# One step of a hybrid decoder: the first prompt tile goes alone through the cross attention's output projection and its first three expert heads

## The chip, the cores and the metric

The kernel runs on one core of one Trainium2 chip. The metric is the device time of one execution in microseconds (us); the figure given is the median of several runs. The trace is one profiled execution of the same program. The engines are TensorE (PE; its weight loads are PEld), VectorE (DVE), ScalarE (ACT), GpSimd (POOL) and SyncE (SP), which issues most of the loads. All loads, those of GpSimd too, run on the core's 16 DMA engines.

## The reference

One layer of a decoder for 256 prompt rows and 8 x 4 sample rows of width 1024, all in float32:

```python
pa, pb, pc, pd = jnp.split(rmsnorm(xp, norm_g[l, 0]) @ w_in[l], IN_SPLITS, axis=-1)
ya, yb, yc, yd = ...                       # four mixers
xp = xp + merge_groups(ya, yb, yc, yd, out_g[l], w_out[l])
xp = xp + cross_attend(rmsnorm(xp, norm_g[l, 1]), ca_wq[l], ca_wo[l], mk, mv)
xp = xp + peer_ffn(rmsnorm(xp, norm_g[l, 2]), peer_wq[l], peer_keys[l], peer_u[l], peer_v[l])
```

and the same for the sample rows with their caches. The change touches the last two lines. cross_attend ends in the projection by ca_wo. peer_ffn is a retrieval of experts: for each row and each of 8 heads, a query (a block of peer_wq), scores against 2 x 128 keys, the 16 best of the 256 sums of the best 16 + 16, and then

```python
act = jax.nn.gelu(jnp.einsum('pd,phkd->phk', xt, u_tab[e_idx]))
out = jnp.einsum('phk,phkd->pd', gate * act, v_tab[e_idx])
```

so each row reads 8 x 16 = 128 expert rows of u and of v, 4 KB each. For 288 rows, with those of the samples spread over 128 partitions, that is 18 rounds of 16 gathers with 128 rows of 8 KB (u and v side by side), 302 MB in all.

## The kernel before, in words

The 288 rows are three tiles: tile 0 (prompt rows 0 to 127), tile 1 (128 to 255) and tile 2 (the 32 sample rows). The weights pass through a ring of three buffers W in blocks of 256 columns (1 MB). A block is loaded by `load_block` on SP (L549) when TensorE has finished the block three places ahead of it. The table `BLOCKS` gives the blocks' order, and who takes them: "A" is tiles 1 and 2, "B" is tile 0, "all" is all three. Blocks of w_out and ca_wo are of form "T": one unit of eight matmuls for each tile (L718, for tile 2 the four-way L714), which VectorE adds to the residual stream X1 (L2028; tile 2 goes into PART, L2030, and is folded by a matmul, L1115). Blocks of ca_wq and peer_wq are of form "F": two units whose columns are the rows of all their tiles (L710), which ScalarE copies out (L1347). Each matmul in the code is a pair in the trace.

Every engine walks through one list, `ORDER`, and does its own part of each stage. There is no scheduler: what stands there is the order of each engine's instructions. Before the change the end of the list is: the projections for the cross attention; `scross_k` (sample scores against the memory keys, L1182), `cross` (prompt attention, L1146 to L1168) and `scross_v` (sample values, L1200, and their transposes, L1208); ca_wo for tiles 1 and 2 (O_A, four blocks) and for tile 0 (O_B, two blocks); the statistics (`stat`: Square and Sqrt on ScalarE, L1517 and L1519, scaling on VectorE, L2054) and transposes (`norm`, L1128, copied out at L1528) of tiles 1 and 2; the first head's query and scores (L1238); the two other blocks for tile 0, with the choice of the first head (`first`, MAX8 and its like from L2106, indices at L2162) between their adds; heads 1 and 2; tile 0's norm; and the second head's choice.

Then come 18 rounds, one for a head of a tile, in the order of tiles 1, 0, 2. In a round each of 16 rows k goes through: a gather on GpSimd (L2283); a dot product with XN on VectorE (L2193); Gelu, a product and a scaled diagonal dg on ScalarE (L1591, L1595, L1600); and two matmuls on TensorE that add the expert row to the output (L1255). In rounds 0 to 6 TensorE also multiplies the remaining peer_wq blocks, one or two products a row, and scores them at the round's end. VectorE chooses the experts of round it + 2 between the dot products of round it. The gathers of the first eight rounds use a ring of eight slots `near`, so gather n waits until TensorE has used row n - 8. The first of them waits for "dve_cx ys", the last write of `scross_out`'s copies (before: of `scross_v`'s), because `near` lies over buffers of the cross attention.

## Time and profile before

| what | value |
|---|---|
| median of 3 runs | 1208.12 us (1206.63 to 1209.36) |
| profiled execution | 1210.43 us |
| its span, first to last instruction | 1208.6 us |
| TensorE busy | 1057.2 us, 87% |
| VectorE busy | 667.2 us, 55% |
| ScalarE busy | 447.3 us, 37% |
| GpSimd busy | 392.1 us, 32% |
| bytes moved | 404.92 MB, mean 335 GB/s |
| chain of waits, by engine | PE 55%, DMA 29%, ACT 8%, DVE 3% |

The page's shares are means over very different stages. Up to about 475 us the kernel computes the mixers and the attention; from there on it is rounds. A stretch has to be read by itself: its busy times, the rate of the DMA engines and the clock that TensorE was granted (1.00 is 2.4 GHz, 0.50 is 1.2 GHz).

### The profile page before, as it was taken

Reading aid. Unit: us, or ns where it says so; the run is one execution under the profiler, and the core shown is the slowest. Engines: PE = TensorE matmul, PEld = TensorE weight load, DVE = VectorE, ACT = ScalarE, POOL = GpSimd, SP = SyncE. Lnnn points to the kernel's source line nnn. Section 1 sums busy time; section 2 is a strip of 40 time slices with the busy share of each in tenths; the row PEclk is TensorE's granted clock in tenths of the full one; section 3 lists DMA queues with packets and bytes.
Section 4 is the critical chain, followed back from the end, with each engine's and each line's share of the span. In section 5 each row is a group of like instructions: output and inputs, shape, how many; then the busy total and the mean of one; then the engine's idle time right before and its main releaser. Section 6 shows DMA issues by size and latency. Waiting matters only on the chain.

```text
span 1208.6 us, 13385 instructions
## 1 busy us (share of the span) xinstructions
PE 1057.2 (87%) x4626; PEld 594.3 (49%) x4626; DVE 667.2 (55%) x1716; ACT 447.3 (37%) x1269; POOL 392.1 (32%) x382
## 2 busy tenths in 40 slices
PE   7999999899899997999999898887778778877776
PEld 5778876675697675544454454322223222222111
DVE  2462236456411338666576667676767676666554
ACT  3232220234122223444443445345434443444343
POOL 0510004650000002534453354463444344444430
PEclk9999999899999998999999999999999999999989
DMA  9431242833996779999999999999999999999994
GB/s 350 159 105 36 70 128 70 303 130 120 357 399 260 317 238 361 428 425 427 426 428 426 427 427 426 428 425 426 427 426 427 427 426 428 425 428 426 427 427 185
DMA packets 62499, 404.92 MB, mean 335 GB/s; under 512 B 8608, under 2 KB 11616, under 8 KB 15968
## 3 DMA queue, kind: packets, MB, share of 16 engines
q0 software_dynamic: 43520, 306.24, 60.4%
q1 hardware_dynamic: 16320, 95.63, 20.8%
q10 hardware_dynamic: 2592, 2.20, 0.5%
q8 instruction: 36, 0.59, 0.2%
q14 instruction: 31, 0.25, 0.1%
HBM read 398.10 MB, written 5.42 MB: 334 GB/s over the span
## 4 chain that ended last, share of the span: by engine, by line
PE 55%; DMA 29%; ACT 8%; DVE 3%; POOL 2%; issue 2%; SPq 0%; ACTq 0%; POOLq 0%; DVEq 0%
PE ps L1255 19%; DMA near<-peer_uv,idx 18%; PE ps L710 14%; DMA far<-peer_uv,idx 9%; PE ps L718 8%; PE ps L839 2%; ACT dg L1600 1%; PE ps L1238 1%; ACT L1580 1%; ACT L1591 1%; DMA W<-w_in 1%; DVE near L2193 1%; DMA W<-w_out 1%; ACT wv L1595 1%; DMA W<-ca_wq 1%
## 5 line engine op out<-in xcount | busy, mean ns | idle before, releaser
L1255 PE MATMUL ps<-near,dg 128*128 128x512 f32 (+1 forms) x896 | 438.0, 615 | 81.6 <-ACT dg L1600 81.6
L2283 POOL DMA_INDIRECT near<-peer_uv,idx x224 | 252.4, 1127 | 408.1 <-PE ps L1255 297.2
L2193 DVE CUSTOM_DVE_ANT_0 near<-near,XN 128x1024 f32<-128x1024 f32 x206 | 252.1, 1224 | 137.0 <-DMA near<-peer_uv,idx 136.2
L1255 PEld LDWEIGHTS ps<-near,dg 128*128 128x128 f32 (+1 forms) x896 | 156.8, 187 | 296.2 <-ACT dg L1600 160.4
L1591 ACT ACTIVATE gl<-act 128x1 f32<-128x1 f32 x288 | 58.1, 202 | 325.6 <-DVE act L2193 325.3
L710 PE MATMUL ps<-xT,W 128*128 128x288 f32 (+2 forms) x832 | 172.5, 344 | 3.7 <-ACT xT L1528 1.6
L710 PEld LDWEIGHTS ps<-xT,W 128*128 128x128 f32 x832 | 133.4, 191 | 71.7 <-issue 57.3
L1255 PE MATMUL ps<-far,dg 128*128 128x512 f32 (+1 forms) x256 | 125.7, 623 | 30.4 <-ACT dg L1600 30.4
L1600 ACT ACTIVATE dg<-const,wv 128x128 f32<-128x128 f32 (+1 forms) x288 | 113.1, 393 | 9.4
L1255 PEld LDWEIGHTS ps<-far,dg 128*128 128x128 f32 (+1 forms) x256 | 40.9, 175 | 114.1 <-ACT dg L1600 72.7
L2283 POOL DMA_INDIRECT far<-peer_uv,idx x64 | 68.1, 1065 | 82.5 <-PE ps L1255 75.2
L1595 ACT ACTIVATE wv<-gl,gn 128x1 f32<-128x1 f32 x288 | 84.9, 295 | 10.4
L2193 DVE CUSTOM_DVE_ANT_0 far<-far,XN 128x1024 f32<-128x1024 f32 x50 | 61.3, 1225 | 41.4 <-DMA far<-peer_uv,idx 41.4
L718 PE MATMUL ps<-W,YT 128*128 128x256 f32 x256 | 59.4, 385 | 3.3 <-DMA W<-w_out 1.6
L718 PEld LDWEIGHTS ps<-W,YT 128*128 128x128 f32 x256 | 47.3, 190 | 16.1 <-issue 5.9
L2236 POOL TENSOR_TENSOR AB<-TOK,const 32x1024 f32<-32x1024 f32 x1 | 1.9, 1886 | 121.3 <-ACT U0n L1416 121.3
L718 PE MATMUL ps<-W,xmT 128*128 128x256 f32 x128 | 34.5, 412 | 0.0
L2193 DVE CUSTOM_DVE_ANT_0 near<-near,gr 128x1024 f32<-128x1024 f32 x18 | 22.0, 1224 | 20.5 <-DMA near<-peer_uv,idx 20.5
L2224 POOL DMA_INDIRECT lfg<-lf_pool,idx x16 | 18.7, 1169 | 43.1 <-DVE idx L1694 38.6
L710 PE MATMUL ps<-xmT,W 128*128 128x256 f32 x128 | 32.4, 392 | 0.0
L2106 DVE MAX8 ts<-SA 128x8 f32<-128x128 f32 x18 | 5.3, 292 | 43.7 <-ACT SA L1574 43.7
L718 PEld LDWEIGHTS ps<-W,xmT 128*128 128x128 f32 x128 | 24.8, 203 | 5.4 <-issue 1.7
(411 smaller groups left out, 1128.2 us busy)
## 6 DMA issues: line engine op xcount, KB each, us to landing
W<-peer_wq SPq DMA_DIRECT2D x11, 1024.0 KB, 7.6
W<-w_in SPq DMA_DIRECT2D x10, 1024.0 KB, 4.8
W<-w_out SPq DMA_DIRECT2D x8, 1024.0 KB, 6.6
MR<-mk_s SPq DMA_DIRECT2D x8, 1024.0 KB, 9.5
W<-ca_wq SPq DMA_DIRECT2D x8, 1024.0 KB, 7.8
MR<-mv_s SPq DMA_DIRECT2D x8, 1024.0 KB, 10.8
W<-ca_wo SPq DMA_DIRECT2D x8, 1024.0 KB, 7.2
W<-ca_wk SPq DMA_DIRECT2D x4, 1024.0 KB, 5.0
```

Of the source, the lines that this page charges most:

```text
L710: ins = mm(PS[:, u % 2, 0:hi - lo], w[:, cc:cc + nn], a[:, k, lo:hi], start=first, stop=last)
L718: ins = mm(PS[0:m, u % 2, 0:nn], a[:, k, t0:t0 + m], w[:, 0:nn], start=first, stop=last)
L839: ins = mm(PS[0:m, bank, i * m:(i + 1) * m], lhs(i), rhs(i), start=True, stop=True)
L1238: ins = mm(ps[:, a:a + NK], qP(2 * h + c)[:, t0:t0 + m], keys[:, 2 * h + c, :], start=True, stop=True, skip_group_check=t == 2)
L1255: ins = mm(PS[0:m, 2 + 2 * t + half, :], dg[:, n % DGS, 0:m], row(n)[:, D + half * 512:D + (half + 1) * 512], start=False, stop=False, ski ...
L1580: A(M["ge"][:, par, :], M["bs"][:, par, :], ACT.Exp, bias=M["gs"][:, par:par + 1], accum_out=M["gs"][:, 2 + par:3 + par]).then_inc(*inc("a ...
L1591: A(M["gl"][:, par, col_k], M["act"][:, par, col_k], ACT.Gelu).then_inc(*inc("act_gl", n))
L1595: A(M["wv"][:, par, col_k], M["gl"][:, par, col_k], ACT.Copy, scale=M["gn"][:, par, col_k])\
L1600: A(dg[:, n % DGS, 0:m], ident if t < 2 else cst("groupsum"), ACT.Copy, scale=M["wv"][:, par, col_k])\
L2193: V.tensor_tensor_reduce(out=u, in0=u, in1=x, scale=1.0, scalar=0.0, op0=ALU.mult, op1=ALU.add, accum_out=M["act"][:, par, k:k + 1]).then_ ...
L2224: G.indirect_dma_start(M["lfg"][:, i, :], None, io["lf_pool"], bass.IndirectOffsetOnAxis(ap=M["idx"][:, i:i + 1], axis=0)).then_inc(S.sem( ...
L2283: G.indirect_dma_start(row(n), None, io["peer_uv"], bass.IndirectOffsetOnAxis(ap=M["idx3"][:, it % 3, k:k + 1], axis=0))\
```

## The change

The second output projection is that by ca_wo. Its eight loads (four blocks, twice) stay eight, but the two passes are split in another way: "first" is tile 1 alone, "rest" is tiles 2 and 0. Between the two stand tile 1's norm and the first three heads of peer_wq for tile 1 alone; for tiles 2 and 0 these three blocks come last ("rest", rounds 5 and 6), with 160 columns instead of the 128 of tile 0 alone.

In `ORDER`, `scross_v` becomes three stages: `scross_v 0` behind the statistics of tile 1, `scross_v 1` behind its norm, and `scross_out` (the transposes and "ys") behind the third head. The choice of the second head is cut into pieces between the adds of "rest" (`second`). Statistics and norm of tiles 2 and 0 move into round 0: Square, Sqrt and scaling behind rows 1 and 2, transposes and copies behind rows 4 and 5; the products of round 0 then stand two to a row in rows 6 to 11 and one to a row after that (`steps_of`). On SP, MK and MV (memory keys and values, 1 MB each) are loaded later, keys ahead of all ca_wo blocks instead of behind three, and the sample rows (gr) behind all of them but ahead of the last eight peer_wq blocks. Some buffers get other places (PART, keys, SA, MR), and the normed tiles another order in xT (`LATE`). GpSimd's code is not changed.

```diff
@@ -50,13 +50,11 @@
     + blocks("ca_wk", "F", "mem", range(4)) + blocks("ca_wv", "T", "mem", range(4))
     + blocks("w_out", "T", "A", range(4)) + blocks("w_out", "T", "B", range(4))
     + blocks("ca_wq", "F", "A", range(4)) + blocks("ca_wq", "F", "B", range(4))
-    + blocks("ca_wo", "T", "A", range(4)) + blocks("ca_wo", "T", "B", range(2))
-    + blocks("peer_wq", "F", "A", range(1)) + blocks("ca_wo", "T", "B", range(2, 4))
-    + blocks("peer_wq", "F", "A", range(1, 3)) + blocks("peer_wq", "F", "all", range(3, 8))
-    + blocks("peer_wq", "F", "B", range(3))
+    + blocks("ca_wo", "T", "first", range(4)) + blocks("peer_wq", "F", "first", range(3)) + blocks("ca_wo", "T", "rest", range(4))
+    + blocks("peer_wq", "F", "all", range(3, 8)) + blocks("peer_wq", "F", "rest", range(3))
 )
-OUT_A, OUT_B, Q_A, Q_B, O_A, O_B, O_C, H_B = 20, 24, 28, 32, 36, 40, 43, 52
-HEAD_A = (42, 45, 46, 47, 48, 49, 50, 51)
+OUT_A, OUT_B, Q_A, Q_B, O_A, O_B, H_B = 20, 24, 28, 32, 36, 43, 52
+HEAD_A = (40, 41, 42, 47, 48, 49, 50, 51)
 RING = 3
 RAW = 2
 GAP = 3
@@ -70,8 +68,9 @@
 TBV, TLF, TCV, TDV, TW = 0, 256, 260, 516, 772
 
 
-COLS_OF = {"all": (0, N), "A": (P, N), "B": (0, P), "mem": (0, MEM)}
-TILES_OF = {"all": (0, 1, 2), "A": (1, 2), "B": (0,), "mem": (0, 1)}
+COLS_OF = {"all": (0, N), "A": (P, N), "B": (0, P), "mem": (0, MEM), "first": (0, P), "rest": (P, N)}
+TILES_OF = {"all": (0, 1, 2), "A": (1, 2), "B": (0,), "mem": (0, 1), "first": (1,), "rest": (2, 0)}
+LATE = {1: 0, 2: P, 0: P + TS}
 ROUND = (1, 0, 2)
 GA, GB = (P, N), (0, P)
@@ -102,7 +101,7 @@
 
 def added(i, t):
 
-    b = {1: (OUT_A + 3, O_A + 3), 0: (OUT_B + 3, O_C + 1), 2: (OUT_A + 3, O_A + 3)}[t][i]
+    b = {1: (OUT_A + 3, O_A + 3), 0: (OUT_B + 3, O_B + 3), 2: (OUT_A + 3, O_B + 3)}[t][i]
     return EVAC[[u for u in range(LAST[b - 1], LAST[b]) if UNITS[u][3] == t][0]][1]
...
@@ -433,12 +435,11 @@
...
+        + [("scross_k", None), ("cross", None)] + [("lin", O_A + i) for i in range(4)]
+        + [("stat", (1, 1)), ("scross_v", 0), ("norm", (1, (1,))), ("scross_v", 1), ("lin", HEAD_A[0]), ("score", (0, "A")),
...
+    def steps_of(it, k):
+
+        if it == 0:
+            return range(0) if k < 6 else range(2 * k - 12, 2 * k - 10) if k < 12 else range(k, k + 1)
+        return range(len(work(it)) * k, len(work(it)) * (k + 1))
...
-        sp.dma_start(MK[:], io["o_memk"]).then_inc(S.sem("mk_in"), 16)
-        sp.dma_start(MV[:], io["o_memv"].rearrange("(k p) n -> p k n", p=P)).then_inc(S.sem("mv_in"), 16)
...
+            if i == 0:
+                sp.wait_ge(*at("dve_gn", (2, GB)))
+                sp.dma_start(MK[:], io["o_memk"]).then_inc(S.sem("mk_in"), 16)
+                sp.dma_start(MV[:], io["o_memv"].rearrange("(k p) n -> p k n", p=P)).then_inc(S.sem("mv_in"), 16)
...
-        for b in range(O_A, O_A + 3):
-            load_block(b)
-        sp.wait_ge(*at("dve_cx", "ys"))
         sp.dma_start(keys[:], io["keysT"]).then_inc(S.sem("keys_in"), 16)
-        for b in range(O_A + 3, O_C + 2):
+        for b in range(O_A, O_B + 4):
             load_block(b)
         sp.wait_ge(*at("dve_nx", (1, 2)))
         for g in range(4):
             sp.dma_start(gr[32 * g:32 * g + 32, 0, :], XN[0:TS, 2, :]).then_inc(S.sem("xs_in"), 16)
-        for b in range(O_C + 2, len(BLOCKS)):
+        for b in range(O_B + 4, len(BLOCKS)):
             load_block(b)
         for t in ROUND:
             t0, m = TILES[t]
@@ -731,8 +737,6 @@
...
                     pe.wait_ge(*at("dve_gn", (g, GA)))
-            elif b == O_A:
...
             elif b == O_A:
+                pe.wait_ge(*at("dve_cx", ("o", len(CUNITS) - 1)))
+            elif b == O_B:
...
                 pe.wait_ge(*at("dve_nx", (i, t)))
+                if i == 1 and t == 2:
+                    pe.wait_ge(*at("act_s", ("A", 2)))
                 for half in range(2):
                     bank = 2 + 2 * t + half
                     for j in range(4):
                         k = 4 * half + j
                         ins = tr(PS[:, bank, j * P:j * P + m], XN[0:m, t, k * P:(k + 1) * P], ident[0:m, 0:m])
                     ins.then_inc(*inc("pe_nx", (i, t, half)))
-            if tiles != (1,):
+            if tiles != (1,) or i == 1:
                 pe.wait_ge(*at("act_nx", (i, tiles[-1], 1)))
 
         def cross():
...
+        def scross_v(j):
+
+            if j == 0:
...
-            ahead((O_A, KC))
+        def scross_out():
+
             for j in range(2):
                 pe.wait_ge(*at("act_cx", ("ox", j)))
+            pe.wait_ge(*at("act_s", ("A", 2)))
...
-            tiles = (1, 2) if who == "A" and h < 3 else (1, 2, 0) if who == "A" else (0,)
+            tiles = (2, 0) if who == "B" else (1,) if h < 3 else (1, 2, 0)
...
-                for x in range(len(blocks) * k, len(blocks) * (k + 1)):
+                if it == 0 and k in (4, 5):
+                    norm((1, ((2,), (0,))[k - 4]))
+                for x in steps_of(it, k) if blocks else ():
                     product(LAST[blocks[0] - 1] + x // KC, x % KC)
...
                     .then_inc(*inc("act_dg", n))
+                if it == 0 and k in (1, 2):
+                    stat_x((1, (2, 0)[k - 1]))
+                if it == 0 and k in (4, 5):
+                    norm((1, ((2,), (0,))[k - 4]))
                 blocks = work(it)
-                step = KC // max(1, len(blocks))
+                step = KC // max(1, len(blocks)) if it else 10
                 if blocks and k and k % step == 0:
                     u = LAST[blocks[0] - 1] + k // step - 1
                     evacuate_units(u, u + 1)
...
 
-            if n == 0:
-                link(V.memset(gs[:], 0.0))
-            for i, _ in enumerate(topk(n)):
-                if n == 0 and i in (5, 10):
-                    add_units(O_C + i // 10)
-            if n:
-                shares(0)
+            link(V.memset(gs[:], 0.0))
+            for _ in topk(n):
+                pass
+
+        choice = topk(1)
+
+        def second(steps):
+
+            for _ in range(steps):
+                next(choice, None)
 
         def rounds(it):
 
                 next(later, None)
+                if it == 0 and k in (1, 2):
+                    stat_x((1, (2, 0)[k - 1]))
                 if k == 13 and it + 1 < NIT:
                     shares(it + 1)
                 if k == 13 and it in (HEADS, 2 * HEADS):
@@ -2212,7 +2234,7 @@
```

TensorE, between the end of the prompt's cross attention and the first head's scores. Before (MR and PTy are the sample values, W with YT is ca_wo, MK with const the transposes of the sample output):

```order
L1168 MATMUL ps<-PTx,MV 128x128 x8
L1191 MATMUL ps<-const,SSx 128x128 x2
L1200 MATMUL ps<-MR,PTy 32x512 x32
L718 MATMUL ps<-W,YT 128x256 x8
L1208 MATMUL ps<-const,MK 128x128 x16
L714 MATMUL ps<-W,YT 32x256 x8
```

After (W with xT is a peer_wq block, keys with qPb the scores):

```order
L1176 MATMUL ps<-PTx,MV 128x128 x8
L724 MATMUL ps<-W,YT 128x256 x32
L1199 MATMUL ps<-const,SSx 128x128 x2
L1207 MATMUL ps<-MR,PTy 32x512 x16
L1136 MATMUL ps<-const,XN 128x128 x8
L1207 MATMUL ps<-MR,PTy 32x512 x16
L716 MATMUL ps<-xT,W 128x128 x16
L1248 MATMUL ps<-keys,qPb 128x128 x2
```

The sample values moved from ahead of ca_wo to behind its four blocks, in two halves around the norm, and the transposes are gone from this place.

SP, from the values of the sample memory on. Before:

```order
L620 DMA MR<-mv_s 128x2048 x8
L549 DMA W<-ca_wo 128x2048 x3
L624 DMA keys<-keysT 128x2048
L549 DMA W<-ca_wo 128x2048 x3
L549 DMA W<-peer_wq 128x2048
L549 DMA W<-ca_wo 128x2048 x2
L629 DMA gr<-XN 32x1024 x4
L549 DMA W<-peer_wq 128x2048 x10
```

After:

```order
L629 DMA MR<-mv_s 128x2048 x8
L630 DMA keys<-keysT 128x2048
L556 DMA W<-ca_wo 128x2048 x4
L556 DMA W<-peer_wq 128x2048 x3
L556 DMA W<-ca_wo 128x2048 x4
L635 DMA gr<-XN 32x1024 x4
L556 DMA W<-peer_wq 128x2048 x8
```

Ahead of the first ca_wo block stand nine loads instead of eight, and the last eight peer_wq blocks stand behind the load that waits for the sample tile's norm.

ScalarE, at the start of round 0 (gl, wv and dg are one row). Before, after the gate of the first head the rows follow each other:

```order
L1580 ACT_TABLE_LOAD
L1580 ACTIVATE ge,gs<-bs,gs 128x16
L1591 ACT_TABLE_LOAD
L1591 ACTIVATE gl<-act 128x1
L1595 ACTIVATE wv<-gl,gn 128x1
L1600 ACTIVATE dg<-const,wv 128x128
```

After, from row 1 on (XN is the Square, softx the Sqrt):

```order
L1604 ACTIVATE gl<-act 128x1
L1608 ACTIVATE wv<-gl,gn 128x1
L1613 ACTIVATE dg<-const,wv 128x128
L1529 ACTIVATE XN,softx<-X_127 32x1024
L1531 ACT_TABLE_LOAD
L1531 ACTIVATE softx<-softx,const 32x1
L1604 ACT_TABLE_LOAD
L1604 ACTIVATE gl<-act 128x1
L1608 ACTIVATE wv<-gl,gn 128x1
L1613 ACTIVATE dg<-const,wv 128x128
L1529 ACTIVATE XN,softx<-X_127 128x1024
L1531 ACT_TABLE_LOAD
```

Square and Sqrt of tile 2 now stand behind row 1 and those of tile 0 behind row 2, each with a table load ahead of the Sqrt and one ahead of the next Gelu.

## Rows read from the trace of the kernel before

**Rows 1.** Busy time by stretch: engines (instructions), granted clock, DMA share, GB/s.
```profile
481.75:1180.00 698.25, 592.41 (x1448) 247.06 (x1446) 456.90 (x1156) 310.34 (x935) 312.50 (x280) 0.98 1.01 427
1180.00:1208.60 28.60, 17.13 (x36) 3.22 (x36) 11.29 (x18) 9.57 (x30) 0.00 (x0) 0.97 0.42 172
```
**Rows 2.** Timeline of VectorE near the end: start us, duration us, instruction, idle before.
```profile
1195.46 1.23 DVE L2193 CUSTOM_DVE_ANT_0 far<-far,gr 128x1024 f32<-128x1024 f32 x1 [1.26 <-DMA far<-peer_uv,idx]
```
**Rows 3.** Timeline of GpSimd: gathers 0, 8 and 24.
```profile
460.33 1.47 POOL L2283 DMA_INDIRECT near<-peer_uv,idx  x1 [99.71 <-DVE idx L2162]
...
481.75 0.94 POOL L2283 DMA_INDIRECT near<-peer_uv,idx  x1 [11.24 <-PE ps L1255]
...
524.51 1.28 POOL L2283 DMA_INDIRECT near<-peer_uv,idx  x1 [7.97 <-PE ps L1255]
```
**Rows 4.** Timeline of SP's queue around the first output projection.
```profile
305.03 0.44 SPq L608 DMA_DIRECT2D MV<-o_memv  x1
308.30 16.32 SPq L549 DMA_DIRECT2D W<-w_out  x4
```
**Rows 5.** Timeline of TensorE between 319 and 472 us.
```profile
319.51 3.72 PE L718 MATMUL ps<-W,YT 128*128 128x256 f32 x16 [1.61 <-DMA W<-w_out]
...
374.30 3.84 PE L710 MATMUL ps<-xT,W 128*128 128x128 f32 x32 [1.07 <-DMA W<-ca_wq]
...
404.03 7.07 PE L1200 MATMUL ps<-MR,PTy 128*32 128x512 f32 x64 [0.47 <-ACT PTy L1556]
411.04 3.72 PE L718 MATMUL ps<-W,YT 128*128 128x256 f32 x16
414.59 1.91 PE L1208 MATMUL ps<-const,MK 128*128 128x128 f32 x16
417.01 1.07 PE L714 MATMUL ps<-W,YT 128*32 128x256 f32 x16 [0.51 <-DVE YT L1969]
...
435.62 1.90 PE L1115 MATMUL ps<-hX,const 128*32 128x512 f32 x4
...
469.67 1.98 PE L1217 MATMUL ps<-X,const 128*128 128x512 f32 x4
```
**Rows 6.** Busy time by stretch while mv_s and three ca_wo blocks land.
```profile
382.50:411.25 28.75, 27.55 (x239) 19.03 (x232) 11.09 (x35) 8.87 (x29) 0.00 (x0) 1.00 0.97 400
```
**Rows 7.** Timeline of TensorE at the start of round 0.
```profile
477.72 3.75 PE L1255 MATMUL ps<-near,dg 128*128 128x512 f32 x4 [5.20 <-ACT dg L1600]
...
484.83 1.88 PE L1255 MATMUL ps<-near,dg 128*128 128x512 f32 x4
486.55 0.65 PE L710 MATMUL ps<-xT,W 128*128 128x288 f32 x2
```
**Rows 8.** Busy time by stretch at the start of round 0.
```profile
477.50:480.00 2.50, 2.28 (x3) 1.18 (x4) 2.50 (x11) 0.97 (x4) 0.00 (x0) 0.50 1.00 423
```
**Rows 9.** Timeline of ScalarE: tile 1's statistics and the copies of its norm.
```profile
431.53 1.06 ACT L1517 ACTIVATE XN<-X 128x1024 f32<-128x1024 f32 x1 [19.33 <-DVE X L2028]
...
432.69 1.28 ACT L1519 ACT_TABLE_LOAD   x1
433.99 0.29 ACT L1519 ACTIVATE softx<-softx,const 128x1 f32<-128x1 f32 x1
...
440.19 1.05 ACT L1528 ACTIVATE xT<-ps 128x512 f32<-128x512 f32 x2
```
**Rows 10.** Timeline of VectorE: scaling, first choice, first dot product.
```profile
434.52 1.29 DVE L2054 SCALAR_TENSOR_TENSOR XN<-X,softx,gr 128x1024 f32<-128x1024 f32 x1
...
450.45 0.29 DVE L2106 MAX8 ts<-SA 128x8 f32<-128x128 f32 x1 [7.91 <-ACT SA L1574]
...
459.38 0.17 DVE L2162 SCALAR_TENSOR_TENSOR idx<-ef 128x16 uint32<-128x16 f32 x1
...
475.30 1.22 DVE L2193 CUSTOM_DVE_ANT_0 near<-near,XN 128x1024 f32<-128x1024 f32 x1
```
**Rows 11.** Loads issued between 513 and 700 us: count, KB, median us to landing.
```profile
W<-peer_wq SPq DMA_DIRECT2D x5, 1024.0 KB, 8.9
```

More of the change, by code:

```diff
@@ L352, in sbuf_map @@
     put("near", NEAR, 2 * D)
-    put("keys", 16, NK)
-    put("SA", NIT, 2, NK)
     put("dg", DGS, P)
@@ L370, in sbuf_map @@
     put("gs", 16)
-    assert at[0] <= nc.sbuf_usable_end, at[0]
+    assert at[0] <= places["QX"], at[0]
+    at[0] = places["QX"]
+    put("keys", 16, NK)
+    put("SA", NIT, 2, NK)
+    assert at[0] <= places["PTx"], at[0]
     at[0] = places["xT"]
@@ L1633, in _ @@
             "gsum": gsum, "stat": stat_x, "norm": norm, "cross": cross, "scross_k": scross_k,
-            "scross_v": scross_v, "score": score, "first": lambda i: gate(0) if i else None, "rounds": rounds, "finish": finish}
+            "scross_v": scross_v, "score": score, "weights": lambda: gate(0), "rounds": rounds, "finish": finish}
         follow(STAGES)
@@ L2214, in _ @@
             "sgu": sgu, "gscale": gscale, "part": part, "stat": stat_x, "cross": cross, "scross_k": scross_k,
-            "scross_v": scross_v, "first": first, "rounds": rounds, "finish": finish}
+            "scross_out": scross_out, "first": first, "second": second, "weights": lambda: shares(0), "rounds": rounds, "finish": finish}
         follow(STAGES)
```

77 lines of the change are left out of this document (36 added, 41 removed).

## The prediction

> **What bounds the kernel now.** I read the busy time by stretch first, then the end, then the gathers' issues, then the engines between 374 and 525 us. From 481.75 us to 1180 us the DMA engines are busy all the time and move 427 GB/s, while TensorE (592 of 698 us) and VectorE (457) are not full [rows 1]. At the end VectorE still idles 1.26 us before a dot product, and the transfer is named as what it waited for [rows 2]. So after 481.75 us two things set the end: how many bytes are left for the DMA engines, and how long they have nothing to do. What was left in this run is 698.25 x 427 GB/s + 28.6 x 172 GB/s = 303.1 MB [rows 1]. The unit is one block or one gather of 128 rows of 8 KB, 1.0486 MB; at 427 GB/s that is 2.456 us.
>
> GpSimd issues gathers 0 to 7 from 460.33 us on, gather 8 only at 481.75 us when TensorE gives a slot back, and gather 24, the first that a row of round 1 pays for, at 524.51 us [rows 3]. Between gathers 8 and 24 lie 42.8 us; 16 gathers and one block are 17 units, 41.8 us. In round 0 the engines free slots just as fast as the DMA engines fill them, with hardly a microsecond to spare. That is where I look for the change's effect.
>
> **The path to round 0.** X is the moment when the first tile's last ca_wo unit leaves TensorE.
>
> Two blocks, MK and MV, were issued just ahead of the fourth w_out block [rows 4], for which TensorE then waited 1.61 us [rows 5]. They move behind; the bytes up to the cross attention stay the same, so I take 1.6 us earlier from here on (bounds 0 and 3).
>
> In the old order TensorE left the cross attention at about 403.2 us (the 404.03 row less its wait and the small transposes) and did 7.07 us of sample values while ca_wo landed [rows 5]. Now ca_wo is first, and its first block stands tenth behind eight mv_s loads and keys. The old queue moved eleven blocks between 382.5 and 411.25 us (28.75 us at 400 GB/s, 2.61 us each) [rows 6]; the tenth is in at 382.5 - 1.6 + 26.1 = 407.0. TensorE is free at 401.6, so it idles 5.4 us. The old kernel shows what follows such a gap: after 5.20 us idle, two pairs of row and projection products take 7.1 us (477.72 to 484.83) instead of the later 2 x 2.2, at a granted clock of 0.50, that is 1.2 GHz [rows 7, 8]. That costs 2.7 us. A unit of 128 tokens takes 3.7 us [rows 5]: X = 407.0 + 2.7 + 4 x 3.7 = 424.5.
>
> From X: an add (0.5, an estimate), Square, table load and Sqrt from 431.53 to 434.28 (2.75) [rows 9]. The sample values now wait for a ScalarE copy that stands behind these: 0.4, then a half of the 7.07 (3.5). Norm transposes and their copies, 2.1, for which TensorE now waits; the other half, 3.5; a projection block of 128 columns, 3.84 [rows 5]; evacuation, score and copy, 1.5 by estimate. Top-k starts at X + 18.1. It took 450.45 to 459.55, with two adds in it that go (0.8): 8.3 [rows 10]. The indices stand at X + 26.4. But GpSimd's first gather still waits for "ys", which moves behind the third head. TensorE does two more heads (5.1 each, to X + 28.0), waits 0.4, transposes 1.91 [rows 5]: gather 0 leaves at about X + 31.6 = 456.1, 4 us earlier than before, not 9.
>
> TensorE goes on: residual 2.0, four blocks of 3.7 + 1.0 (the 32-row unit), the fold 1.9 [rows 5]; then VectorE's add and the last step of the second choice, 2.4 by estimate. First dot product: X + 30.3 + 2.0 + 18.8 + 1.9 + 2.4 = X + 55.4 = 479.9, against 475.30 [rows 10]: 4.6 later. Gather 8 follows as before 6.45 us behind it, at 486.4.
>
> **What is left at gather 8.** SP waits for the sample tile's norm ahead of the last eight peer_wq blocks, and this norm is now made in round 0. So blocks 47 to 49, requested ahead of round 0 until now, are still to come: 280 gathers and 8 blocks instead of 280 and 5, plus 0.5 MB of sample rows. Before, some 2.5 MB of older requests were in flight (303.1 less 285 units, 1.2 MB of outputs and about 0.5 of instructions, by the page). Now nothing is, as the eight rows have 30 us to land in. 3 x 1.0486 + 0.5 - 2.5 = 1.1 MB, 2.6 us more.
>
> **Round 0**, from the first dot product D. Rows 0 and 1 go as before. After dot product 1 VectorE waits for the sample tile's statistics: ScalarE ends row 1 at D + 3.9, Square to Sqrt 2.75 [rows 9], reciprocal and scaling 1.5 [rows 10]: dot product 2 starts at D + 8.2, and with the other tile's statistics dot product 3 at D + 14.8 (1.2 + 1.0 + 2.75 + 1.5 later). Row 3 reaches TensorE at D + 17.2; in the old run the fourth row was there by about D + 12. Behind that gap row 3 runs at half clock, 3.4; row 4, 1.7; transposes and copies for the sample tile, 1.3; row 5 with its diagonal, 2.8; the same for the other tile, 2.1; a diagonal, 1.1: row 6 starts at D + 29.6. Rows 6 to 11 carry two products each, 1.72 + 2 x 0.48 (a product's 0.65 less its overlap) [rows 7]: 16.1. ScalarE's two table loads and its evacuation at row 10 add some 2. Rows 12 to 15, 2.2 each: D + 56.5. From there to gather 24 the old run needs 8.9 us (the 7.97 us of idle and the 0.94 us issue ahead of it) [rows 3]: D + 65.4, that is 59.0 us behind gather 8. The DMA engines have 16 gathers and blocks 47 to 50 to move, 20 units, 49.1 us. They stand idle for 9.9 us.
>
> Then they start from an empty queue, for which I put 2 us (between 0 and 3). In rounds 1 to 5 TensorE's pace equals the DMA engines' as it did, so what is lost stays lost.
>
> The Trainium skill (ScalarE: Activation LUTs, What ACT_TABLE_LOAD costs) says that each switch to another table set costs a load of about 1.28 us and a drain of about 1.38 us, and this speaks against the change: it puts two Sqrt among the Gelu, four switches. The trace agrees with the load, 1.28 us, and shows no drain: the load starts within 0.2 us of the Square's end [rows 9]. By the page's figure the sum would be 5.5 us more, an estimate; I go by the row.
>
> **Sum.** 4.6 + 2.6 + 9.9 + 2 = 19.1 us. The profiled execution took 1210.43 us, so it would take 1229.5; the median shown is 1208.12, which gives 1227.2 us.
>
> At nothing: the projection's weights, in two passes as before (eight blocks, in another split); three blocks of 128 instead of 160 columns, some 2 us of TensorE, taken into the 3.84; the last three blocks with 160 columns instead of 128, behind gathers in rounds 5 and 6, where TensorE has no product in most rows afterwards (without that cover, 2 us); the new places in memory. The last ca_wo block is requested some 9.4 us ahead of its use and blocks among gathers landed in 8.9 [rows 11]; if it is late, 1 to 5 us.
>
> Bounds: clock 0 to 5; wait for ca_wo 0 to 8; idle in round 0 0 to 15; the rest as named. The lower ends of the idle, the clock and the start-up together give 19.1 - 9.9 - 2.7 - 2 = 4.5; the upper ones some 28.
>
> **Rivals.**
> (a) Eight landed rows bridge round 0: VectorE and ScalarE catch up after the statistics, and gathers 8 to 23 go out no more slowly than they land. For it: 8 rows are 20 us of transfer. Against: they lie in slots, and no gather can be issued before TensorE has used one. 19.1 - 9.9 - 2 = 7.2: 1215.
> (b) Faster: TensorE's waits ahead of round 0 vanish. If ca_wo is there by 402, TensorE keeps its clock and the sample values need not wait for the statistics, then 5.4 (the wait), 2.7 (the clock), 3.3 (the statistics) and 1.2 (the norm's copies), 12.6 us, go from the path, the first dot product comes at 467.3 instead of 475.3, and with (a) this is -8.0 + 2.6 = -5.4: 1203. It decides for faster once the first dot product is ahead of about 472. For it: TensorE has about as much to do as before. Against: the queue's order, and ScalarE's.
> (c) The last ca_wo block falls behind the eight gathers: 12 us on top, 1239. Against: rows 11.
> (d) Nothing shows: the two shifts cancel, 1208.
>
> **Chances.** Forecast 0.70, (a) 0.12, (b) 0.10, (c) 0.04, (d) 0.04. The forecast's own range is 1219 to 1235 (clock and round 0, each half-way to its bounds). For 8 in 10 I go down to 1211, which takes in (a), and leave (b), (d) and most of (c) out. A difference of less than 0.2% (2.4 us) can't be told from none: faster 0.10, same 0.05, slower 0.85.
>
> **What would show it.** TensorE idle for about 5 us ahead of the first ca_wo product and slow behind it; first gather near 456; first dot product near 480; VectorE waiting twice for ScalarE in round 0, some 4 us each; gather 24 some 59 us behind gather 8; GB/s below 400 between 480 and 545 and back at 427 from there. I am wrong if the DMA engines show no gap in round 0, if the first dot product comes ahead of 475, or if rounds 1 to 5 make up what round 0 lost.

## The result, and the profile after

The changed kernel took 1235.84 us (median of 4 runs, 1227.84 to 1239.88) against 1208.74 for the kernel before on the same chip: a ratio of 1.0187, 95% interval 1.0152 to 1.0221. In a second session it was 1.0163 (1.0125 to 1.0201). By these ratios it is slower by 20 to 23 us, where 19.1 were forecast. All runs here are of the fast state; in the first session the medians lie further apart (27.1 us) than the ratio says, in the second 20.4 us. The first session's median also lies 0.8 us above the forecast's own range of 1219 to 1235; the second's, 1231.54, lies in it. The profiled execution of the changed kernel took 1234.58 us, its span is 1232.8.

The stretch between gather 8 and gather 24 says most of it in one line a kernel. Busy time by stretch, first before, then after (columns as in [rows 1]):

```profile
481.75:524.51 42.76, 40.19 (x110) 20.69 (x109) 26.31 (x71) 18.71 (x56) 19.22 (x16) 0.95 1.01 427
```
```profile
492.64:550.35 57.71, 43.44 (x126) 21.91 (x125) 29.47 (x75) 25.00 (x67) 15.65 (x16) 0.94 0.95 361
550.00:1200.00 650.00, 557.83 (x1346) 232.95 (x1345) 428.96 (x1087) 291.69 (x880) 292.93 (x264) 0.97 1.01 425
```

The DMA engines moved 427 GB/s there before and 361 now: 57.71 x 66 / 427 = 8.9 us of full rate are missing. From 550 us on they run at 425, so nothing of that comes back.

From gather 8 to the end, before and then after:

```profile
481.75:1208.60 726.85, 609.54 (x1484) 250.28 (x1482) 468.19 (x1174) 319.91 (x964) 312.50 (x280) 0.98 0.99 417
```
```profile
492.64:1232.80 740.16, 621.54 (x1512) 258.36 (x1510) 471.74 (x1182) 327.56 (x981) 308.58 (x280) 0.97 0.98 411
```

Time times rate is 303.1 MB before and 304.2 after: about 1.1 MB more were left to move at gather 8.

GpSimd's gathers 0, 8 and 24 after, which answer to [rows 3]:

```profile
462.52 0.98 POOL L2305 DMA_INDIRECT near<-peer_uv,idx  x1 [97.75 <-DVE YT L1986]
...
492.64 0.94 POOL L2305 DMA_INDIRECT near<-peer_uv,idx  x1 [20.43 <-PE ps L1265]
...
550.35 1.42 POOL L2305 DMA_INDIRECT near<-peer_uv,idx  x1 [6.30 <-PE ps L1265]
```

TensorE on the way there, which answers to [rows 5, 7]: the sample keys' product (the first work behind the ca_wq blocks), the first ca_wo product, the first half of the sample values, and rows 0, 2, 3, 5, 6 and 11 of round 0:

```profile
383.48 7.11 PE L1190 MATMUL ps<-MR,QX 128*32 128x256 f32 x128 [0.41 <-issue]
...
415.64 16.34 PE L724 MATMUL ps<-W,YT 128*128 128x256 f32 x64 [7.37 <-issue]
...
435.55 3.64 PE L1207 MATMUL ps<-MR,PTy 128*32 128x512 f32 x32 [3.35 <-ACT PTy L1570]
...
488.85 5.23 PE L1265 MATMUL ps<-near,dg 128*128 128x512 f32 x8 [4.37 <-ACT dg L1613]
...
496.66 1.99 PE L1265 MATMUL ps<-near,dg 128*128 128x512 f32 x4 [2.58 <-ACT dg L1613]
502.97 6.70 PE L1265 MATMUL ps<-near,dg 128*128 128x512 f32 x8 [4.32 <-ACT dg L1613]
...
511.58 1.95 PE L1265 MATMUL ps<-near,dg 128*128 128x512 f32 x4 [1.31 <-ACT dg L1613]
...
516.09 1.95 PE L1265 MATMUL ps<-near,dg 128*128 128x512 f32 x4 [1.68 <-ACT dg L1613]
...
531.57 1.98 PE L1265 MATMUL ps<-near,dg 128*128 128x512 f32 x4 [1.80 <-ACT dg L1613]
```

These lines show a 7.37 us hole ahead of ca_wo (the profile names no releaser for it, only "issue"; what it waited for is settled by e_wo below), with a slow clock behind it. The first line below runs from the first mv_s load to the first ca_wo product, the second has the clock (third column from the right: 0.50, that is 1.2 GHz, which answers to [rows 8]):

```profile
387.40:415.64 28.24, 20.14 (x173) 16.73 (x165) 11.09 (x35) 7.39 (x26) 0.00 (x0) 0.96 0.98 403
415.00:420.00 5.00, 4.36 (x10) 3.53 (x11) 0.00 (x0) 0.00 (x0) 0.00 (x0) 0.50 0.72 301
```

In round 0 TensorE waits for a diagonal again and again. VectorE shows why, at dot products 0 to 3:

```profile
486.52 1.22 DVE L2213 CUSTOM_DVE_ANT_0 near<-near,XN 128x1024 f32<-128x1024 f32 x1
...
492.95 0.15 DVE L2070 RECIPROCAL softx<-softx 32x1 f32<-32x1 f32 x1 [2.63 <-ACT softx L1531]
...
494.34 1.27 DVE L2213 CUSTOM_DVE_ANT_0 near<-near,XN 128x1024 f32<-128x1024 f32 x1
...
499.29 0.16 DVE L2070 RECIPROCAL softx<-softx 128x1 f32<-128x1 f32 x1 [3.27 <-ACT softx L1531]
...
500.69 1.22 DVE L2213 CUSTOM_DVE_ANT_0 near<-near,XN 128x1024 f32<-128x1024 f32 x1
```

It waits twice for the statistics. On ScalarE the table loads among them look as in [rows 9]:

```profile
491.12 0.18 ACT L1529 ACTIVATION_READ_ACCUMULATOR XN<-X 32x1 f32 x1
491.33 1.28 ACT L1531 ACT_TABLE_LOAD   x1
492.62 0.29 ACT L1531 ACTIVATE softx<-softx,const 32x1 f32<-32x1 f32 x1
492.93 1.28 ACT L1604 ACT_TABLE_LOAD   x1
```

**How the traces are compared.** Two profiled executions do not start the changed part at the same time. The first of the last two square products of the group norm is work that no edit touches:

```profile
298.45 1.24 PE L1114 MATMUL ps<-SQ,const 128*128 128x288 f32 x4 [0.37 <-ACT SQ L1519]
```
```profile
296.49 1.24 PE L1108 MATMUL ps<-SQ,const 128*128 128x288 f32 x4 [0.37 <-ACT SQ L1507]
```

(after, then before). Over the 14 profiles it starts between 293.73 and 301.30 us. In 13 of them it goes with the granted clock between 180 and 240 us. Busy time by stretch, of the changed kernel's second profile (293.78) and of e_stat (300.07):

```profile
180.00:240.00 60.00, 55.73 (x354) 40.34 (x351) 33.52 (x66) 12.16 (x34) 29.68 (x25) 0.97 0.50 187
```
```profile
180.00:240.00 60.00, 56.59 (x329) 40.67 (x327) 29.60 (x53) 10.29 (x28) 24.57 (x20) 0.86 0.39 142
```

Granted clocks of 0.97 and 0.86 in the same work; at 0.91 the product starts at 296.4 to 298.5, at 0.83 at 301.3. The exception is e_rows, with 1.00 and 297.4, so the clock is not all of it. The table counts every start from that product (S), which takes this part of the spread out of the traces; it stays in the times. "Forecast" is the prediction's times less 296.49. "End" is the span less S. Dot 0 is the first dot product.

| kernel | first ca_wo | gather 0 | dot 0 | gather 8 | gather 24 | end | ratio to before (95%) |
|---|---|---|---|---|---|---|---|
| before | 114.6* | 163.8 | 178.8 | 185.3 | 228.0 | 912.1 | 1 |
| forecast | 110.5 | 159.6 | 183.4 | 189.9 | 248.9 | 931.2 | |
| after | 117.2 | 164.1 | 188.1 | 194.2 | 251.9 | 934.4 | 1.0187 (1.0152-1.0221) |
| after_again | 115.1 | 165.7 | 189.4 | 195.8 | 252.4 | 936.2 | 1.0163 (1.0125-1.0201) |
| e_mk | 112.4 | 162.9 | 186.4 | 192.8 | 248.9 | 931.3 | 1.0170 (1.0130-1.0210) |
| e_wo | 109.6 | 154.2 | 177.7 | 183.9 | 241.4 | 924.1 | 1.0110 (1.0072-1.0148) |
| e_stat | 116.2 | 166.8 | 193.1 | 199.5 | 249.2 | 931.9 | 1.0124 (1.0086-1.0162) |
| e_xs | 115.2 | 163.1 | 186.6 | 193.0 | 249.5 | 936.8 | 1.0224 (1.0198-1.0250) |
| e_evac | 115.1 | 161.7 | 185.1 | 191.4 | 245.3 | 927.8 | 1.0186 (1.0163-1.0209) |
| e_all | 106.2 | 152.5 | 179.1 | 185.5 | 235.0 | 920.8 | 1.0059 (1.0035-1.0083) |
| e_rows | 104.8 | 151.0 | 157.1 | 163.0 | 245.9 | 931.3 | 1.0173 (1.0130-1.0216) |
| e_ctrl | 107.6 | 153.8 | 180.4 | 186.8 | 231.6 | 914.1 | 0.9999 (0.9971-1.0026) |
| e_best | 107.5 | 153.8 | 162.9 | 178.6 | 228.0 | 912.2 | 1.0001 (0.9971-1.0030) |
| e_fin1 | 106.9 | 153.2 | 162.3 | 177.9 | 225.0 | 909.9 | 0.9957 (0.9931-0.9983) |
| e_fin2 | 106.9 | 153.2 | 162.3 | 170.8 | 227.6 | 909.8 | 0.9970 (0.9950-0.9989) |

*In the kernel before the sample values come first, and ca_wo is not waited for.

Some spread is left behind S. The first half of the sample values (L1207 in the changed kernel) takes 3.64 us in after, e_wo and e_evac, 5.2 to 5.3 in e_xs, e_all and from e_rows on, and 6.6 in after_again, e_mk and e_stat; in after_again the granted clock there is 0.54, in after 1.00. No edit aims at that. So runs are best compared at gather 8 with the profile of the changed kernel that has the same clock there.

### The profile page after: what moved, and what is told of

The parts are those of the page before. It is cut to its first block, busy times and chain, and to the rows that moved or that the text cites. A ratio compares the mean times of both kernels' runs of the same rounds, so it can differ in the third digit from the quotient of the medians.

```text
span 1232.8 us, 13389 instructions
## 1 busy us (share of the span) xinstructions
PE 1066.5 (87%) x4626; PEld 599.8 (49%) x4626; DVE 665.1 (54%) x1716; ACT 450.9 (37%) x1273; POOL 387.6 (31%) x382
## 4 chain that ended last, share of the span: by engine, by line
PE 57%; DMA 26%; ACT 9%; DVE 4%; issue 2%; POOL 1%; SPq 1%; ACTq 0%; POOLq 0%; DVEq 0%
PE ps L1265 22%; DMA near<-peer_uv,idx 16%; PE ps L716 14%; PE ps L724 8%; DMA far<-peer_uv,idx 7%; DMA W<-ca_wq 2%; PE ps L845 2%; PE ps L1248 1%; ACT dg L1613 1%; DVE near L2213 1%; ACT L1604 1%; ACT L1593 1%; DMA W<-w_in 1%; ACT wv L1608 1%; DMA W<-ca_wo 1%
## 5 line engine op out<-in xcount | busy, mean ns | idle before, releaser
L1265 PE MATMUL ps<-near,dg 128*128 128x512 f32 (+1 forms) x896 | 444.1, 625 | 81.0 <-ACT dg L1613 80.5
L2305 POOL DMA_INDIRECT near<-peer_uv,idx x224 | 249.7, 1115 | 430.2 <-PE ps L1265 322.9
L1265 PEld LDWEIGHTS ps<-near,dg 128*128 128x128 f32 (+1 forms) x896 | 160.9, 190 | 299.2 <-ACT dg L1613 156.5
L2045 DVE TENSOR_TENSOR X<-X,ps 128x256 f32<-128x256 f32 x16 | 6.7, 421 | 47.4 <-PE ps L724 43.7
```

The source lines that it names most:

```text
L1265: ins = mm(PS[0:m, 2 + 2 * t + half, :], dg[:, n % DGS, 0:m], row(n)[:, D + half * 512:D + (half + 1) * 512], start=False, stop=False, ski ...
L2305: G.indirect_dma_start(row(n), None, io["peer_uv"], bass.IndirectOffsetOnAxis(ap=M["idx3"][:, it % 3, k:k + 1], axis=0))\
```

## The experiments

The theory at their start: the loss is made of four parts, MK and MV among the ca_wq blocks, ca_wo behind mv_s (a wait and a slow clock), the statistics in round 0, and blocks 47 to 49 behind the sample rows. The rivals: what comes earlier only waits in round 0; or round 0 is long for its products, not for the statistics. Edits are shown abridged.

**after_again**, the changed kernel unaltered.

> The changed kernel again, unaltered, as the level the experiments are held against. Its four timed runs lay 12 us apart, those of the kernel before 4 us, and the longer ones had the lower mean granted clock (0.966 and 0.967 at 1237.09 and 1239.88, 0.978 at 1227.84). If the spread is the TensorE clock's, the runs here lie again between 1227 and 1240 with the long ones at the low clock, and the median is 1236 +- 2. If it were chance of one session, all runs lie within 4 us.

Median 1231.54 us, 1229.93 to 1235.21: not 1236 +- 2. The spread is 5 us, between the two alternatives, and the low clocks do not go with the long runs throughout (0.975 at 1234.45). Its profile agrees with the first one within 2.1 us in the table's columns.

**e_mk**

```
-            if i == 0:                       # among the ca_wq blocks
-                sp.dma_start(MK...); sp.dma_start(MV...)
+        sp.dma_start(MK...); sp.dma_start(MV...)   # behind the last ca_wq block
```

> Part of the change undone otherwise: MK and MV are loaded behind the last ca_wq block instead of among them. Theory: among the ca_wq blocks they held the blocks up (TensorE waited 3.6 us for ca_wq blocks in the profile, and scross_k's first product came at 383.48 after 378.55 before, of which 2 us stood before any changed instruction). Then the waits for ca_wq go, gather 8 comes 3 to 4.5 us earlier than 492.64, and the time falls by as much, to 1231 to 1233. Rival (that DMA works at its full rate there and only the order differs, so that the wait moves to the ca_wo blocks behind): the first ca_wo product waits longer than 7.37 us by what was saved, and the time stays at 1236 +- 1.

The sample keys' product starts 80.4 us behind S, against 85.0 and 83.1 in the changed kernel's two profiles. Over all profiles it starts at 83.0 to 85.0 where the two blocks lie among the ca_wq blocks (six profiles), and TensorE waits 3.5 to 3.8 us for ca_wq there; where they lie behind (seven), it starts at 79.5 to 82.3, with waits of 1.1 to 2.1 us. So the blocks do hold the ca_wq stream up, by 2.6 us in the mean. The first ca_wo block is chained behind it and the same hole follows, 7.23 us. This run also was slow in the first half of the sample values, as after_again was (6.57 us):

```profile
429.38 6.55 PE L1206 MATMUL ps<-MR,PTy 128*32 128x512 f32 x32 [3.35 <-ACT PTy L1569]
```

Against after_again, which has the same slow product, the 2.75 us gained at the sample keys are all there at gather 8 (2.96). The ratio, 1.0170, can't tell that from nothing. The mechanism is shown; its worth in time is not.

**e_wo**

```
+        for b in range(O_A, O_A + 3): load_block(b)
         for b in (0, 2, 1, 3, 4, 6, 5, 7):   # mv_s
```

> The first three ca_wo blocks are issued ahead of the mv_s blocks and the keys, as in the kernel before; the rest is the changed kernel. Theory: the 7.37 us in which TensorE waited ahead of the first ca_wo product, and the half clock that followed it (0.50 in 415 to 420), were the price of their place in the queue, and mv_s has time enough. Then that wait is below 1 us, the end of the first tile's projection moves from 432.0 to about 424, gather 8 to 483 to 486, and the time falls by 7 to 9 us to 1227 to 1229. Rival (the balance of the gathers against the DMA rate in round 0 sets the end, and what comes earlier there waits): gather 8 moves as said, but gather 24 stays near 550 and the time falls by under 2 us.

```profile
407.39 14.08 PE L726 MATMUL ps<-W,YT 128*128 128x256 f32 x64 [0.52 <-DVE YT L2093]
```

The hole is gone, and the 64 products take 14.08 us instead of 16.34, together 9.1 us. SP issues the three blocks at 371.53 us, 14 us ahead of its first mv_s load (385.78), which waits for a buffer that the sample keys' product frees. In the changed kernel they stood behind that wait, while the DMA engines moved 4 GB/s (383.48 to 387.40). Gather 8 comes 10.3 and 11.9 us earlier than in the two profiles of the changed kernel, gather 24 10.5 and 11.0: all of it is kept, and the rival that the gain would wait in round 0 falls. In time it is 0.53 to 0.77% (6 to 9 us).

**e_stat**

```
-                if it == 0 and k in (1, 2): stat_x(...)     # ScalarE and VectorE
+  ("lin", O_B + 3), ("stat_a", (1, 0)), ("part", 1), ("stat_a", (1, 2)), ("second", 4),
+  ("stat_d", (1, 0)), ("stat_d", (1, 2))
```

> The statistics of tiles 0 and 2 (ScalarE's Square and Sqrt, VectorE's part) are done ahead of round 0 instead of behind its first and second dot product; the norms stay in it. Theory: in round 0 they hold VectorE's dots back (2.63 and 3.27 us of waiting, dot 2 at D+7.8, dot 3 at D+14.2), the gathers' buffers come free late, and the DMA runs dry (29 GB/s in 490 to 495). Then the first dot comes up to 3 us later, dot 3 at about D+6, gather 24 about 8 to 11 us nearer to gather 8 than the 57.7 now, and the time falls by 5 to 9 us to 1227 to 1231. Rival one (round 0 is long for the norms and the eight products of heads that it carries on TensorE, not for the statistics): gather 24 stays 55 to 58 behind gather 8 and the time stays within 2 us of 1236 or rises by the 3. Rival two (the DMA's own rate in round 0 is lower, 304 to 347 GB/s against 427 later, so that nothing in front of it counts): the same with the gaps gone from VectorE.

The dots run through, and TensorE's first five rows are one train, but it starts later:

```profile
495.49 11.52 PE L1266 MATMUL ps<-near,dg 128*128 128x512 f32 x20 [7.13 <-ACT dg L1614]
```

Gather 8 is 3.7 to 5.3 us later, gather 24 comes 49.7 us behind it instead of 56.6 to 57.7. So the statistics are worth 7 to 8 us of round 0, not the 8 to 11 forecast, and more than half of that is paid ahead of it. In time it is 0.4 to 0.6%, 5 to 8 us. Rival one takes the rest: the two norms (waits of 1.31 and 1.68 us) and ScalarE at row 10, which e_evac and e_ctrl go on to move, and two products a row, which no run takes out.

**e_evac**, **e_xs**, **e_all** and **e_rows** are of one session. e_evac:

```
-                step = ... if it else 10
+                step = ... if it else 12
```

> The changed kernel, with ScalarE's copy of the first unit of head 3 in round 0 behind row 12 instead of row 10. Theory: at row 10 ScalarE stands before that copy until TensorE has made the product (7.75 us of idle time), its two table loads for the gate come behind it, and the diagonal of row 11 is late by 1.80 us on TensorE and the gather behind it by 2.6 (steps of 4.76 instead of 2.2 there). Behind row 12 the gate runs while ScalarE is ahead, the long step goes to 2.2 to 2.7, and gather 24 comes 2 us nearer to gather 8. Rival (the step only moves to row 13): gather 24 stays 56.6 to 57.7 behind gather 8. Either way the time falls by no more than 2.5 us.

Gather 24 is 53.9 us behind gather 8, 2.7 to 3.8 less: the rival falls. (That gather 8 itself is 2.8 to 4.4 us earlier is not the edit's, which lies behind it.) The ratio, 1.0186, shows nothing of it.

**e_xs**

```
-  sample rows' loads ahead of blocks 47 to 54
+  sample rows' loads behind them
```

> The changed kernel, with the loads of the sample rows moved behind all peer_wq blocks on SP's queue, so that blocks 47 to 49 no longer stand behind the wait for the samples' norm. Theory (the prediction's balance at gather 8): their bytes move in the idle 435 to 465 us instead of in round 0, gather 24 and the end come 2.6 to 5 us earlier, 1227 to 1230 us against the unaltered kernel's 1231.5 of the last session. Rival (round 0 is paced by buffers that come free, not by bytes): no load in round 0 is waited for now, so the time stays within 1.5 us of the unaltered kernel's.

Gather 24 stays 56.5 us behind gather 8: the three blocks cost nothing in this round 0. Some 2.2 MB that are no longer left at gather 8 (743.80 us x 406 GB/s = 302.0 MB) only leave the DMA engines more idle: the rate between gathers 8 and 24 is 321 GB/s instead of 361. And the end comes 687.3 us behind gather 24 instead of 682.5 and 683.8. The rows, 0.5 MB from 32 partitions to 32, are now copied at 706 us, among gathers:

```profile
700.00:708.00 8.00, 7.41 (x27) 3.92 (x25) 2.47 (x4) 1.31 (x4) 3.03 (x4) 1.00 1.01 427
708.00:716.00 8.00, 6.01 (x16) 3.02 (x15) 6.27 (x24) 4.39 (x14) 1.57 (x1) 0.79 1.02 413
716.00:724.00 8.00, 8.00 (x31) 4.76 (x30) 4.75 (x13) 2.06 (x8) 3.84 (x4) 1.00 1.02 353
```

The changed kernel, without the copy there, has 429 GB/s in the second of these stretches, and in the third:

```profile
716.00:724.00 8.00, 8.00 (x31) 4.83 (x30) 5.91 (x15) 3.18 (x11) 4.97 (x5) 1.00 1.01 427
```

With the copy the share stays full and the rate falls: (14 + 74) x 8 / 427 = 1.6 us lost, besides the 1.2 us of the bytes. In round 0 the rival is right, buffers and not bytes; both theories' times missed. The ratio, 1.0224, lies above those of the changed kernel, though the intervals overlap, and the profile's end is 0.5 and 2.4 us later.

**e_all**: e_mk, e_wo, e_stat and e_xs together.

> Four edits together on the changed kernel: MK and MV behind the ca_wq blocks, the first three ca_wo blocks ahead of mv_s, the statistics of tiles 0 and 2 ahead of round 0, the sample rows behind all peer_wq blocks. Counted in each trace from the last square products of the group norm, which no edit touches, the single edits took 10 to 12 us (ca_wo), 3 to 5 (MK and MV) and 2.4 to 4.3 (statistics) off the rest of the run; counted by medians they took 5.7, none and 3.2. Theory one (the traces are right and the savings add up): 16 to 20 us off, 1212 to 1216 us, still above the kernel before. Theory two (the medians are right): 8 to 9 off, 1222 to 1225. Gather 8 about 184 to 186 us behind the square products, gather 24 about 49 to 50 behind gather 8.

1.0059, 12.6 to 15.5 us off: between the two theories. Gathers 8 and 24 are where theory one put them (185.5, and 49.6 behind); the late sample rows are seen at the end (685.8 us behind gather 24 instead of 682.5 and 683.8).

**e_rows**

```
+  ("lin", O_B), ("early", (0, 4)), ("lin", O_B + 1), ("early", (4, 8)), ("lin", O_B + 2), ("lin", O_B + 3), ...
+  # "early": these rows of round 0 on TensorE, ScalarE and VectorE
```

> The order that the changed kernel could have had: MK and MV, ca_wo and the sample rows as in the experiment with four edits, and rows 0 to 8 of round 0 taken through before and between the blocks of the rest's output projection, whose statistics, norms and products of head 3 then fall on rows 9 to 15. Theory (the changed kernel loses because TensorE does 19 us of projection between the first gathers and the first dot product, while the DMA engines are idle for want of free buffers): the first dot product comes about 5 us behind gather 0 instead of 24, gathers 8 to 15 run beside the projection, gather 24 comes about 15 us earlier than with the ca_wo edit alone, and the time is 1203 to 1212 us, as fast as the kernel before or faster. Rival (what is not done ahead of round 0 is only done in it: rows 9 to 15 stretch by as much): gather 24 and the end stay where the four edits put them, 1212 to 1225 us.

The rival's mechanism holds, and by more than it said: rows 9 to 15 stretch so far that gather 24 and the end come 10.9 and 10.5 us later than in e_all, and the time, 1229.92 us, lies above both ranges. The first dot product comes 6.0 us behind gather 0 and the DMA engines run full from 460 to 500 us, but then they are dry:

```profile
490.00:500.00 10.00, 6.57 (x37) 3.73 (x36) 4.42 (x7) 4.69 (x8) 0.00 (x0) 1.00 1.02 428
500.00:510.00 10.00, 6.50 (x16) 2.78 (x16) 9.86 (x34) 4.15 (x12) 2.87 (x2) 0.83 0.17 46
510.00:520.00 10.00, 5.25 (x15) 2.42 (x16) 9.26 (x25) 6.92 (x19) 1.51 (x1) 0.77 0.74 288
```

Rows 8 to 15, with statistics, norms and in rows 11 to 15 three or four products each, take TensorE until 536 us, the scores until 539, and the next row starts at 541. Gather 24 comes 82.9 us behind gather 8.

**e_ctrl** and **e_best** take what held so far. e_ctrl: e_mk, e_wo, e_stat, e_evac, and on ScalarE `if it == 0 and k in (5, 6)` instead of `(4, 5)` for the norms' copies.

> On the changed kernel: MK and MV behind the ca_wq blocks, ca_wo ahead of mv_s, the statistics of tiles 0 and 2 ahead of round 0, the sample rows back at their old place on SP's queue, ScalarE's copy of head 3's first unit behind row 12, and its copies for the norms of tiles 2 and 0 one row later (behind the diagonals of rows 5 and 6), so that TensorE's next row finds its diagonal ready. Theory (each saving read from a trace adds up): the four edits took 13.6 to 15.4 us off the run behind the square products, the sample rows cost 3.3 of that back, the copy behind row 12 brings 2.7 to 3.8 and the norms about 2 (waits of 1.31 and 1.68 us on TensorE); gather 24 comes 44 to 46 us behind gather 8, and the time is 1210 to 1214 us, within 2 us of the kernel before. Rival (the DMA engines' bytes set round 0 by now, not the buffers): gather 24 stays 48 to 50 behind gather 8 and the time stays at 1215 to 1218.

0.9999 (0.9971 to 1.0026): the whole loss is gone. Gather 24 is 44.8 us behind gather 8. But TensorE still waits 7.13 us for the first diagonal, as in e_stat.

e_best does the dot products of rows 0 to 3 earlier (and takes the choice of round 2 two steps a row instead of one, for the rows that are left):

```
+  ("lin", O_B), ("second", 4), ("early", (0, 1)), ("lin", O_B + 1), ("second", 4), ("early", (1, 2)), ("lin", O_B + 2),
+  ("second", 4), ("early", (2, 4)), ("lin", O_B + 3), ("stat_a", (1, 0)), ...   # "early" on ScalarE and VectorE only
```

> The kernel of e_ctrl, with the dot products and diagonals (VectorE and ScalarE) of rows 0 to 3 of round 0 done beside the rest's output projection, as soon as their gathers land; TensorE's order is the same. Theory (behind the projection TensorE waited 7.1 us for the first diagonal while the statistics ran, and the buffers of gathers 0 to 3 came free only then): TensorE takes rows 0 to 3 right behind the fold, the statistics run beside them, gather 8 comes 6 to 8 us earlier than in e_ctrl, and so does the end: 1203 to 1207 us, below the kernel before. Rival (TensorE waits for row 4 instead, since VectorE and ScalarE come to it only behind the statistics): gather 8 comes as much earlier, gather 24 by under 3 us, and the time falls by under 3 us against e_ctrl.

Gather 8 comes 8.2 us earlier, gather 24 3.6, the end 1.9, the time is the same: the rival, if a little over its 3 us at gather 24, and not for row 4. TensorE takes rows 0 to 4 in one train from 474.34 us, and then the next thing is late:

```profile
493.85 1.24 PE L718 MATMUL ps<-xT,W 128*128 128x288 f32 x4 [3.74 <-DMA W<-peer_wq]
```

That is block 47, behind the sample rows: the place that cost nothing in the changed kernel's round 0, as e_xs showed, costs 3.74 us here.

**e_fin1** and **e_fin2**. e_fin1 loads blocks 47 to 49, then the sample rows, then the rest. e_fin2 adds TensorE's rows 0 and 1 between the third and fourth block.

> The kernel of e_best, with the sample rows loaded behind blocks 47 to 49 instead of ahead of them (block 50 and later stay behind them). Theory (from 490 us the DMA engines of e_best run at 424 to 428 GB/s to the end, so that only bytes moved before count; in 470 to 490 they moved 350 to 365 GB/s, and TensorE waited 3.74 us for block 47): the blocks land by 480, that wait goes, gather 24 and the end come 2 to 4 us earlier, 1208 to 1211 us, 0.1 to 0.3% below the kernel before. Rival (gathers 8 to 12 and the blocks share the engines then, and what the one gains the other loses): the wait goes, gathers 9 to 14 land later by as much, and the time stays within 1 us of e_best's.

> The kernel of e_fin1, with TensorE's products of rows 0 and 1 of round 0 between the third and the fourth block of the rest's output projection, so that gathers 8 and 9 start some 5 us earlier, in 469 to 473 instead of 476.6 and 478.3. Theory (bytes moved before 490 us are what counts, and 470 to 480 has 78 GB/s free): about 0.8 MB more are moved by 480, gather 24 and the end come another 1 to 2 us earlier than in e_fin1. Rival (the fourth block, the fold and the statistics end 3.8 us later, and VectorE's row 4 with them, so TensorE waits there): gather 8 comes 5 us earlier, gather 24 does not, and the time is that of e_fin1 or up to 2 us more.

e_fin1 is 0.4% faster than the kernel before, and faster than the changed one: 1206.13 us, 0.9957 (0.9931 to 0.9983). The wait for block 47 is gone, gather 24 comes 3.0 us earlier than in the kernel before and in e_best. e_fin2 moves gather 8 by 7.2 us and neither the end (909.8 after 909.9) nor, outside the intervals, the time: its rival holds. Its gather 24 is even 2.6 us later than e_fin1's at the same end, so gather 24 tells the end only to within some 3 us.

## Why the prediction was right, and where its steps were not

The sign, the place and the size came out: 19.1 us forecast, 22.2 and 24.1 from S to the end in the two profiles. In the forecast's own terms, in us:

| term | forecast | after | after_again |
|---|---|---|---|
| gather 8 later | 4.6 | 8.9 | 10.5 |
| bytes left at gather 8 | 2.6 | 2.6 | 2.9 |
| DMA engines idle between gathers 8 and 24 | 9.9 | 8.9 | 7.4 |
| what is left over (start-up) | 2 | 1.8 | 3.3 |
| sum | 19.1 | 22.2 | 24.1 |

The second row is 1.1 and 1.2 MB at 427 GB/s, good to about 1 us, as the rates are whole numbers; after_again moves 411 GB/s for 740.44 us, and 371 for the 56.61 us between gathers 8 and 24. From gather 8 on the forecast holds as a sum, 14.5 against 13.3 and 13.6. The term that was mis-sized is the path ahead of it: the wait for ca_wo and what stands before it, 4.3 and 5.9 us too small. The rest was 1.2 and 0.9 too large, which hides a little of that in the total. Step by step, times from S:

- **MK and MV, "1.6 us earlier"**: wrong in sign. The 1.61 us wait for w_out did go (no wait between 321.54 and 326.19), but the two blocks now hold the ca_wq stream up. The sample keys' product started at 82.1 before, was to start at 80.5 and starts at 85.0 and 83.1; e_mk, without them there, at 80.4. I counted the bytes up to the cross attention as the same and overlooked that each ca_wq block has a due time inside that stretch.
- **ca_wo tenth in the queue, "idles 5.4"**: right mechanism, too small. Idle 7.37 and 7.19 us: the first product starts 32.0 to 32.2 us behind the sample keys' product in all six profiles with this order, where the forecast had 30.0. The rate taken from [rows 6] held (403 GB/s against 400), but the stretch moved 28.24 x 403 = 11.4 MB, 10.9 blocks and not ten. That the two ca_wo blocks queued behind the first moved beside it would fit; it is not shown.
- **Clock, 2.7**: held for the ca_wo products, 16.34 and 17.06 against 14.08 us, 2.3 and 3.0 more. In after_again another 2.9 us went in the sample values (6.57 against 3.64), at a granted clock of 0.54 behind a wait of 3.35 us; the sum had no term for that.
- **First dot product, X + 55.4**: 54.5 in the first profile, 57.2 in the second, which is that slow product. Gather 0 held as X + 31.6 too (30.5 and 33.5), but X itself came 5.5 and 4.2 us late, so gather 0 is no earlier than before (164.1 and 165.7 against 163.8) where 4 us were forecast. Gather 8 follows dot 0 by 6.1 and 6.4 us against 6.45.
- **Balance, 2.6 us for blocks 47 to 49**: the bytes were there, but they are no price of their own. With these blocks loaded ahead, e_xs has the same round 0. The slots come free late here, and bytes waiting in a queue cost nothing; only the sum of this term and the idle time counts. Only in e_best, where the slots are early, the blocks are late.
- **Round 0, gather 24 59.0 us behind gather 8**: held, 57.7 and 56.6, and in its parts: dot product 2 at D + 7.8 (8.2), dot product 3 at D + 14.2 (14.8), row 6 at D + 29.6 (29.6). VectorE's two waits are 2.63 and 3.27 us, not some 4. Of the 8.9 us of missing rate some 2 are by estimate the sample rows' copy, issued at 494.44 (last section). The start-up of 2 us is shown by no run; the last row of the table is only what the others leave. The end lies 682.5 us behind gather 24, 682.3 by the forecast.

Rival (a), that eight landed rows bridge round 0, is refuted by the 361 GB/s. Rival (b) named the wait for ca_wo and its clock, and e_wo takes both back. The other two waits that it named, of the sample values for tile 1's statistics (3.35 us) and of TensorE for the norm's copies (1.10), stand in e_ctrl as well (3.35 and 1.11). The rest that e_ctrl wins back comes from MK and MV and from round 0: the statistics of tiles 0 and 2 and ScalarE's copies.

The Trainium skill (ScalarE: Activation LUTs, What ACT_TABLE_LOAD costs) has a drain of about 1.38 us at each switch of table set. The four loads around the two Sqrt of round 0 take 1.28 us each, start within 0.03 us of the end of the row before them, and each Sqrt follows its load 0.01 us behind. The trace decides against the drain once more.

What stays open: e_mk gains 3.0 us in the trace at gather 8 and e_evac 2.7 to 3.8 between gathers 8 and 24, and nothing that the times can show; with 5 or 6 runs the intervals are 5 to 10 us wide. Nor does any run explain why the first half of the sample values is slow in some profiles and not in others.
